# One over the softmax sums, sent through memory to all partitions instead of spread by fp32 matmuls

### What does this kernel compute?

```python
logits = einsum('bqhmd,bkhmd->bhmqk', q, k) * (DK_A ** -0.5)      # two maps m per head
logits = where(visible, logits + bias, NEG_INF)
p = softmax(logits, axis=-1)
attn = p[:, :, 0] - lam * p[:, :, 1]
o = einsum('bhqk,bkhd->bqhd', attn, v)
return rms_norm(o, g_subln) * (1.0 - lam_init)                    # norm over the 128 values of a head
```

### What was edited?

For the heads 0, 1 and 2 of the steps 1 to 7 (21 of 32 heads), r is written to a scratch tensor in memory (4 KB) and read back with a stride of zero over the partitions (128 times 4 KB) into the epilogue's buffers 2 and 3. Both transfers are issued by SyncE behind the loads of the next head's fourth unit. The products on VectorE then read r from SBUF, in slots e+10 and e+11 in place of e+6 and e+8; the square, the norm and the output come three slots later. Projection groups are kept out of the slots e+14 and e+15 alone; before, they were kept out of e+6 to e+12. Step 0 and the last head of each step stay as they were.

```diff
+        self.Rd = dscr("Rd", [NS, 4, 1024], F32)
...
-            taken = {g for e in ends[:-1] for g in range(e + 6, e + 13)}
+            taken = {g for e in ends[:-1] for g in (range(e + 14, e + 16) if i > 0 else range(e + 6, e + 13))}
...
+    def far(self, hd):
+
+        return hd["a"][0] > 0 and hd["h"] < 3
+
+    def ending(self, i, g, near, far):
+
+        for distance, kind in ((near, False), (far, True)):
+            hd = None if distance is None else self.ended(i, g - distance)
+            if hd and self.far(hd) == kind:
+                return hd
+        return None
+
     def pe_head_stages(self, pe, w, i, g):
 
-        if self.ended(i, g - 6):
-            self.pe_head_r(pe, w, self.ended(i, g - 6), 0)
-        if self.ended(i, g - 8):
-            self.pe_head_r(pe, w, self.ended(i, g - 8), 1)
-        if self.ended(i, g - 11):
-            self.pe_head_norm(pe, w, self.ended(i, g - 11))
+        if self.ending(i, g, 6, None):
+            self.pe_head_r(pe, w, self.ending(i, g, 6, None), 0)
+        if self.ending(i, g, 8, None):
+            self.pe_head_r(pe, w, self.ending(i, g, 8, None), 1)
+        if self.ending(i, g, 11, 14):
+            self.pe_head_norm(pe, w, self.ending(i, g, 11, 14))
...
     def act_head_stages(self, act, w, i, g):
 
-        if self.ended(i, g - 9):
-            self.act_head_square(act, w, self.ended(i, g - 9), 2)
...
+        if self.ending(i, g, 9, 12):
+            self.act_head_square(act, w, self.ending(i, g, 9, 12), 2)
...
     def dve_head_first(self, dve, w, hd):
...
-        dve.tensor_tensor(out=self.epi[:, 0, :], in0=self.ps[:, 7, :], in1=self.epi[:, 0, :], op=ALU.mult).then_inc(*m.inc("dve_epi", ("epi mul", a, 0)))
+        spread = self.epi[:, 2, :] if self.far(hd) else self.ps[:, 7, :]
+        dve.tensor_tensor(out=self.epi[:, 0, :], in0=spread, in1=self.epi[:, 0, :], op=ALU.mult).then_inc(*m.inc("dve_epi", ("epi mul", a, 0)))
...
-        if self.ended(i, g - 6) and not copied:
-            self.dve_head_first(dve, w, self.ended(i, g - 6))
-        if self.ended(i, g - 8):
-            self.dve_head_second(dve, w, self.ended(i, g - 8))
-        if self.ended(i, g - 13):
-            self.dve_head_out(dve, w, self.ended(i, g - 13), 2, 3)
+        if self.ending(i, g, 6, 10) and not copied:
+            self.dve_head_first(dve, w, self.ending(i, g, 6, 10))
+        if self.ending(i, g, 8, 11):
+            self.dve_head_second(dve, w, self.ending(i, g, 8, 11))
+        if self.ending(i, g, 13, 16):
+            self.dve_head_out(dve, w, self.ending(i, g, 13, 16), 2, 3)
...
+    def sp_spread(self, sp, w, hd):
+
+        m, a, (i, h) = self.m, hd["a"], hd["a"]
+        w.wait_ge(*m.at("epi r", a))
+        sp.dma_start(out=self.Rd[i, h].rearrange("(g c) -> g c", g=4), in_=self.rsum[0:128:32, :]).then_inc(*m.landed("dma_rout", ("r out", a)))
+        if h > 0:
+            w.wait_ge(*m.at("oT", hd["st"], h - 1, 0))
+        w.wait_ge(*m.at("r out", a))
+        sp.dma_start(out=self.epi[:, 2:4, :].rearrange("p a q -> p (a q)"), in_=AP(self.Rd.tensor, (4 * i + h) * 1024, [[0, 128], [1, 1024]])).then_inc(
+            *m.landed("dma_rin", ("epi spread", a, 0), ("epi spread", a, 1)))
+
     def sp_step(self, sp, w, i):
...
             self.sp_unit(sp, w, hd, n)
+            if i > 0 and k >= 2 * i + 5 and (k - 2 * i - 5) % (2 * i + 2) == 0:
+                self.sp_spread(sp, w, self.heads[4 * i + (k - 2 * i - 5) // (2 * i + 2)])
```

More of the change, by code:

```diff
@@ L1617, in act_head_stages @@
     def act_head_stages(self, act, w, i, g):
-        if self.ended(i, g - 9):
-            self.act_head_square(act, w, self.ended(i, g - 9), 2)
[L1621 to L1624, removed]
+        if self.ending(i, g, 9, 12):
+            self.act_head_square(act, w, self.ending(i, g, 9, 12), 2)
+        if self.ending(i, g, 11, 14):
+            self.act_head_rstd_ln(act, w, self.ending(i, g, 11, 14), 7, 3)
+        if self.ending(i, g, 12, 15):
+            self.act_head_rstd_exp(act, w, self.ending(i, g, 12, 15), 3)
     def act_ff_gate(self, act, w, i, j):
@@ L2256, in dve_head_second @@
         w.wait_ge(*m.at("av copied", a, 1))
-        dve.scalar_tensor_tensor(out=self.epi[:, 1, :], in0=self.ps[:, 7, :], scalar=self.nlam, in1=self.epi[:, 1, :], op0=ALU.mult, op1=ALU.mult).then_inc(*m.inc("dve_epi", ("epi mul", a, 1)))
+        spread = self.epi[:, 3, :] if self.far(hd) else self.ps[:, 7, :]
+        dve.scalar_tensor_tensor(out=self.epi[:, 1, :], in0=spread, scalar=self.nlam, in1=self.epi[:, 1, :], op0=ALU.mult, op1=ALU.mult).then_inc(*m.inc("dve_epi", ("epi mul", a, 1)))
         w.wait_ge(*m.at("epi mul", a, 1))
```

### Where does the old version spend its time?

One profiled execution on the slowest core, in us unless ns is written; L12 is line 12 of the kernel. 1 busy time (PEld: TensorE's weight loads), 2 busy tenths in 40 slices (PEclk: granted clock), 3 DMA queues, 4 the chain that ended last, 5 costly groups with the idle time before them and its releaser, 6 DMA issues.

```text
span 3671.7 us, 57354 instructions; the slowest of 8 cores (3625.0 to 3671.7 us)
## 1 busy us (share of the span) xinstructions
PE 3168.6 (86%) x18915; PEld 1334.2 (36%) x19268; DVE 1710.9 (47%) x2964; ACT 1865.8 (51%) x2759; POOL 323.2 (9%) x509
## 2 busy tenths in 40 slices
PE   4777775788988798898989998899988999989988
PEld 3333332333433343334433344333433334422244
DVE  2533431455346534564346534565345644356532
ACT  4234321564256415672267635677356784289920
POOL 1310221101100010001001100000001000000000
PEclk9977888899989999999999999999999999999999
DMA  9685799713552254424443344423444233432132
GB/s 167 128 158 137 154 186 201 212 50 129 194 168 86 73 176 162 131 78 149 164 138 110 101 149 146 154 87 92 154 149 150 87 107 111 138 110 65 57 115 104
DMA packets 221239, 479.89 MB, mean 131 GB/s; under 512 B 20169, under 2 KB 162704, under 8 KB 196440
## 3 DMA queue, kind: packets, MB, share of 16 engines
q1 hardware_dynamic: 116730, 295.55, 24.2%
q0 software_dynamic: 104224, 180.65, 21.4%
HBM read 454.36 MB, written 78.91 MB: 145 GB/s over the span
## 4 chain that ended last, share of the span: by engine, by line
PE 66%; DMA 11%; DVE 8%; ACT 7%; issue 6%; POOL 0%; another core or an unknown queue 0%; DVEq 0%; ACTq 0%; POOLq 0%; SPq 0%
PE psall L787 13%; PE psall L1033 11%; PE psall L1177 8%; PE psall L1181 8%; PE psall L1016 8%; PE psall L1206 5%; DMA s_ktb<-KT 3%; ACT s_ffT L1605 3%; PE psall L1134 3%; PE psall L1068 2%; DMA s_wring<-wu 2%; PE psall L1078 2%; DMA s_xf<-xs 2%; DVE s_lg L2295 2%; PE psall L785 1%
## 5 line engine op out<-in xcount | busy, mean ns | idle before, releaser
L1605 ACT ACTIVATE s_ffT<-psall 128x1024 bf16<-128x1024 f32 (+3 forms) x1024 | 968.6, 987 | 339.9 <-PE psall L1016 229.8
L1033 PE MATMUL psall<-s_ffT,s_vsb 128*128 128x512 bf16 (+2 forms) x2188 | 658.0, 381 | 25.5 <-issue 15.4
L1016 PE MATMUL psall<-s_qT,s_ktb 64*128 64x512 bf16 (+2 forms) x2304 | 447.7, 383 | 117.4 <-ACT s_ffT L1605 59.5
L2295 DVE TENSOR_TENSOR s_lg<-s_lg,s_ffT 128x1024 f32<-128x1024 f32 x296 | 363.6, 1228 | 113.1 <-ACT s_ffT L1605 103.7
L787 PE MATMUL psall<-s_wring,s_hO 128*128 128x512 bf16 x1494 | 366.9, 383 | 22.5 <-DVE s_lg L2326 8.8
L1177 PE MATMUL psall<-s_hN,s_wring 128*128 128x512 bf16 x1368 | 337.4, 387 | 44.7 <-DMA s_wring<-wu 38.1
L2349 DVE TENSOR_TENSOR s_ffT<-psall,s_lg 128x512 bf16<-128x512 f32 x176 | 121.7, 691 | 504.6 <-PE psall L1181 478.2
L1206 PE MATMUL psall<-s_wring,s_ffT 128*128 128x512 bf16 x1367 | 339.1, 392 | 12.8 <-DMA s_wring<-wd 9.4
L1631 ACT ACTIVATE s_lg<-psall 128x512 f32<-128x512 f32 x176 | 105.2, 598 | 454.4 <-PE psall L1177 451.4
L1181 PE MATMUL psall<-s_hN,s_wring 128*128 128x512 bf16 x1381 | 333.9, 382 | 1.4
L1016 PEld LDWEIGHTS psall<-s_qT,s_ktb 64*128 64x128 bf16 x2304 | 117.2, 93 | 564.5 <-issue 563.3
(11 more groups left out here) (323 smaller groups left out, 3350.8 us busy)
## 6 DMA issues: line engine op xcount, KB each, us to landing
s_wring<-Wgu SPq DMA_DIRECT2D x77, 1024.0 KB, 5.1
s_wring<-Wi SPq DMA_DIRECT2D x48, 1024.0 KB, 5.7
s_ktb<-KT SPq DMA_DIRECT2D x288, 128.0 KB, 2.2
s_vsb<-VS SPq DMA_DIRECT2D x288, 128.0 KB, 2.1
s_wring<-Wd SPq DMA_DIRECT2D x28, 1024.0 KB, 6.0
s_rt<-rope POOLq DMA_DIRECT2D x88, 256.0 KB, 3.6
s_wring<-w_in POOLq DMA_DIRECT2D x16, 1024.0 KB, 18.8
s_xo<-xs POOLq DMA_DIRECT2D x32, 512.0 KB, 11.7
```

The source lines that it names most:

```text
L1016: mm = pe.matmul(self.ps[:, b, c0:512], lhsT=self.ktb[half, n % KV, cut], rhs=self.qT[half, h, c0:512], start=True, stop=True)
L1033: mm = pe.matmul(ps[:, 4 + k, c0:512], lhsT=self.vsb[:, n % KV, cut], rhs=self.P[:, g % RING, k, c0:512], start=first, stop=last)
L1605: act.activation(out=self.P[:, g % RING, :, c0:512], in_=ps[:, b0:b0 + 2, c0:512], func=AF.Exp, scale=0.125, bias=bias).then_inc(*m.inc("a ...
L2295: dve.tensor_tensor(out=self.lg[:, :, :], in0=self.lg[:, :, :], in1=new, op=ALU.add).then_inc(*m.inc("dve_sums", ("dve sum", a, t)))
```

### What were the times without the change?

| what | before |
|---|---|
| median time of 2 runs (lowest to highest) | 3674.16 us (3670.93 to 3677.38) |
| the profiled execution: its own time, its span | 3673.21 us, 3671.7 us |
| TensorE busy, share of the span | 3168.6 us, 86% |
| ScalarE busy | 1865.8 us, 51% |
| VectorE busy | 1710.9 us, 47% |
| TensorE's share of the chain that ended last | 66% |
| exponentials (L1605, without a column bias) | 968.6 us in 1024 instructions, mean 987 ns |
| spreading matmuls (L1078) | 72.5 us in 256 records, for 32 heads |
| VectorE idle before L2251 and L2257, waiting for L1078 | 70.6 us and 57.8 us |

### What did the forecast say?

TensorE was taken to set the pace in the attention of steps 1 to 6, with ScalarE at 94 us and TensorE at 93 in step 7. 3674 - 44 - 7 + 15 = 3638 us, between 3608 and 3676.

### Faster or slower?

Change in run time: +1.2%.

| what | before | after |
|---|---|---|
| median time, all runs | 3674.92 us | 3725.63 us |
| ratio of the times, after to before | | 1.0117, 95% interval 1.0081 to 1.0153 |
| the profiled execution: its own time, its span | 3673.21, 3671.7 us | 3720.9, 3719.1 us |
| TensorE busy | 3168.6 us | 3155.4 us |
| mean granted clock of TensorE, by core | 0.947 to 0.951 | 0.938 to 0.942 |

What follows compares the result with a forecast made beforehand.

Steps and rivals of the forecast that it cites:

- the removed matmuls: Attention, 21 heads: two groups of spreading matmuls fewer; 2.2 us at 18 heads, 1.5 us at three, 44 us.
- 7 us for the plan: Projections in slots freed behind each head: more fills in steps 1 to 3, evener rest; 5 to 10 us gained.
- The sum of 51 us: Whole kernel: predicted gain from removed matmuls, 44 us, and the projection plan, 7 us, before the cost of waiting.
- the four more groups that I expected: Attention of steps 1 to 3: freed slots let each step fill perhaps four more projection groups.
- my 1.5 us there: Step 7, three heads: exponentials wait for logits behind the spreading matmuls, so removing these gains 1.5 us a head.
- 2.2 us after r was ready: Step 7, SyncE: r ready at 3425.3 us, its write reached behind the values' load near 3427.5 us.
- I had 2.2 and 3.6: Route through memory: two transfers in series, at least 2.2 and 3.6 us, put r in place near 3433 us.
- a wait of 3 us: VectorE, slot e+10: asks for r near 3430 us, gets it near 3433, so stands about 3 us.
- the ring of seven slots: Attention: absorbs most of VectorE's wait in the long steps; 0.7 us a head left, 15 us in all.
- step 1 as the place where the wait goes through: Step 1: the next head needs biases from VectorE in those slots, so its wait of about 3 us goes through.
- The way to the other side: All 21 heads: VectorE's wait and queued transfers cost 4 us each, 84 us against 51; about 3707 us, no separate chance.

### Why was the prediction wrong?

**The outcome.** The change made the kernel 1.2% slower, about 43 us, where 3638 us, 1% faster, was forecast. The main cause is the wait of VectorE for r, one over the sums, which comes too late through memory: 103.2 us in 21 waits on the slowest core. It costs 80 to 90 us: the attention took 90.7 us less without the two transfers (mean of the cores, one profiled execution each), and the two ratios to the kernel before differ by some 83 us. With the two transfers left out (VectorE multiplies by a table in SBUF in place of r) and all else kept, the kernel took 3630 us, 0.989 of the time before (interval 0.9847 to 0.9934); with them issued one unit of loads earlier 3637 and 3640 us in single runs; with them issued as in the change but every stage that uses r three slots further on 3626 us, 0.9869 (0.9815 to 0.9923). With all of those stages moved except VectorE's products it took 3708 and 3717 us: it is the slot in which VectorE asks for r that decides.

**What it removes.** I put 2.2 us a head for the removed matmuls where TensorE leads and 1.5 us in step 7, 44 us in sum, and 7 us for the plan. The sum of 51 us nearly held. Without transfers the mean core took 47 us less than before (attention 1545.9 against 1562.7 us, the rest 2059.2 against 2089.1 us). No run separates matmuls and plan; in steps 4 to 6, where the number of filled groups stays, a head's attention became 2.1 us shorter (19.2 us in nine heads). In step 3 the three heads gained 0.5 us together, and the four more groups that I expected there did not come: the plan fills four more in steps 1 and 2 alone. In step 7, where the plan has no part, a head became 2.2 us shorter (65.5 against 67.7 us from one head's end to the next): even where ScalarE is 94% busy about the whole of the matmuls' time lay on the path, so my 1.5 us there was too little.

**When r arrives.** I had SyncE come to the write 2.2 us after r was ready; it was 4.4 us on the mean, 3.0 in step 7, as it stands in order behind a load of values that waits for a buffer. The write took 2.0 us to the read's issue, the read 4.3 us to its landing (I had 2.2 and 3.6). I gave VectorE a wait of 3 us; it was 4.9 us (slowest core). The forecast was made from step 7 alone; in the steps with filled projections SyncE is later still.

**What the wait costs.** This is the step that failed. I let the ring of seven slots (ScalarE may run seven tiles ahead of VectorE's sums of the exponentials) absorb most of it, 0.7 us a head and 15 us in all; it cost 4.3 us a head and 90 us. I also had the steps the wrong way round: beside filled groups that wait for bank 7, I named step 1 as the place where the wait goes through, and let the long steps absorb most of it. Step 1 lost least, 6.6 us in three heads, as VectorE came late to r by itself and waited 1.5 us a head; steps 2 to 6 lost 11.0 to 14.5 us each and step 7, with the most slots and no filled group, 16.1 us (attention with the transfers less attention without, mean of the cores). The ring covers one of VectorE's duties alone, the sums of the exponentials. Its other work stands behind the wait in the same order: the bias of slot e+12 (e is a head's last slot), for which ScalarE stood 7.08 us in step 2, and the reading of bank 7, for which TensorE stood 3.78 us at one head of step 6 (in the kernel with the square moved). And there is a carrier that I had not named: ScalarE's square in e+12, ahead of the next exponential, 4.10 us in step 7. It waited in steps 5 and 6 too, 8.4 and 6.4 us in three heads. With the square and what follows it moved by three slots, step 7's attention fell from 278.1 to 266.8 us, and the kernel stayed at 3708 and 3717 us, since the others carried the wait in the steps before.

**The clock.** It was not in the sum. TensorE's lower level (1.2 GHz) lasted 92.8 us in the attention before, 179.5 us after, 93.4 us without transfers: the waits bring it. How much of the 90 us is the clock's stays open in the steps with projections. At half the clock the 86.1 us more can cost TensorE at most 43 us of work, an estimate from these two times. In step 7 a head was 4.9 us longer with the transfers than without, of which 4.2 us had come about by the end of the wait (slot e+13 began 17.7 us after the head's end, against 13.5 us) and 0.7 us in the slots behind it, of which 4.5 us a head were at the lower level. There the wait itself is the larger part by far.

**The way to the other side.** The prediction also priced the wait going through in full, 4 us at each of 21 heads and so about 3707 us. That is close to what was measured, 4.3 us a head and 3707 to 3727 us, and by the way that it names, VectorE's wait holding up biases, drains and exponentials; the square was not in it. Yet 3707 us lay outside the range that I stated, up to 3676 us.

### What carries over to other kernels?

When work leaves a busy engine for a longer route, price the wait of the engine that takes it up by everything that stands behind it in that engine's order, and then by the first instruction of each other engine that needs any of it; a buffer ring covers only the one product that it holds. Count a transfer from the moment at which its issuing queue comes free, not from when its data are ready: here that was 4.4 of 10.7 us, and moving two lines by one unit of loads was worth some 2% of the kernel (3637 and 3640 us against 3707 to 3727). And stages set by slots are set in time only as long as the slots keep their length: where slots get shorter, a route of fixed length comes too late.

### What did the runs show of the hardware?

Two dependent transfers, 4 KB out of SBUF and 512 KB read back to 128 partitions from one 4 KB row, take 6.3 us from the first issue to the landing of the second (2.0 and 4.3, mean of 168). The Trainium skill, "DMA: Bandwidth & Descriptors", section "Rules for kernel authors", advises to issue a transfer early, compute, and wait late; the kernel that issued earlier and the one that waited later agree, with 3637 and 3626 us against 3707 to 3727.

Four microseconds almost without matmuls (0.11 us of them) brought the granted clock in step 7 from 1.00 to 0.57 over the next seven, in which pairs of logits took 0.61 us, not 0.39.
